# The inverse of the recurrence on one core: doubling steps fused by direction, four array quarters, a pair of PSUM banks for each direction

## The chip, the cores and the metric

One Trainium2 chip, one of its cores. The metric is the device time of one execution in microseconds (us), lower is better. TensorE is called PE, VectorE DVE, ScalarE ACT, GpSimdE POOL and SyncE SP, as in the profile. PE writes its products to PSUM, which has eight banks of 512 fp32 columns on 128 partitions; ACT and DVE read them there.

## What is computed

Two transformer blocks run on 256 tokens of width 1024, in fp32: the first has a retention layer, a gated linear recurrence and two feed-forward layers, the second mixes tokens in three ways at once and ends with a layer that looks up 16384 expert rows. The change touches the token mixing of the second block only: a delta-rule recurrence (RWKV) in both directions of time, and beside it a neighbourhood attention (NA) of 8 heads over the same tokens.

```python
def wkv_scan(state0, r, kk, v, decay, b, k, reverse):
    def step(S, inp):
        r_t, kk_t, v_t, w_t, b_t, k_t = inp
        sa = jnp.einsum('bhij,bhj->bhi', S, kk_t)
        S = S * w_t[:, :, None, :] - sa[..., None] * b_t[:, :, None, :] + v_t[..., None] * k_t[:, :, None, :]
        return S, jnp.einsum('bhij,bhj->bhi', S, r_t)
    return lax.scan(step, state0, (r, kk, v, decay, b, k), reverse=reverse)
```

It runs over 256 context tokens and then over 256 tokens of the sequence, for 4 heads of 64 channels and for both directions (`reverse`).

## The kernel before

All engines run programs written out by hand, in order, with semaphores between them. Nothing is scheduled at run time: an instruction that waits holds up all that stands behind it on its engine.

**The recurrence in chunks.** The 512 tokens are cut into four tiles of 128 (`k` = 0 to 3), and each tile into two chunks of 64. Within a chunk the recurrence is a triangular system, and the kernel inverts its 64x64 matrix for each head and chunk by doubling. A tile and direction (`d`) goes through these items, each for 4 heads: `cum` (running sums of the decay), `tr` (transposes), `ab` and, in the last two tiles, `l` (products of 64x64), `bv`, `lev` (the inverse of the smallest blocks), five levels of `t`, `y`, `xy` (below), `ug` and `mn` (the inverse applied, and the chunk's transfer matrices), `rt` in the last two tiles, and `st`, which carries the state from chunk to chunk and adds to the output.

**A level.** With X the inverse so far, kept transposed (`inv_t`), `t` turns X back with a product by the identity (L2776), `y` multiplies A's part of this level by X (L2781), ACT copies both from PSUM to `inv` and `a_x` (L1345), `xy` multiplies the two (L2787), and DVE subtracts the result from `inv_t` (L2048). Each of the three items is eight fp32 matmuls of 64x64 by 64 columns, four (head pair, parity) times two chunks. The profile counts each fp32 matmul as two records, so an item has 16, and 32 for both directions. Chunk 0 lies on partitions 0 to 63 and chunk 1 on 64 to 127, both as input rows and as output partitions, so that an item works in two of the four 64x64 quarters of PE's array. `ab`, `l`, `mn` and a part of `rt` write each result to both halves of the partitions and work in all four; they use two banks at once (`PAIRED`).

**Neighbourhood attention beside it.** A pair of heads is scored by `ns` (L2656, L2659), DVE takes the row maxima in `nm` (L1990, L1991), ACT the exponentials in `nx` (L1404), PE turns them in `nt` (L2667), ACT copies them, and PE multiplies by the values in `no` (L2680). `ny` normalises eight heads. Other small work on DVE is `bm` (a mask added to the attention's bias), `cv` and `rg`.

**What sets the order.** `rwkv_plan` lists the items of the recurrence with the two directions in turn, and `mixed_plan` puts the NA items at counted places of that list, a head every `NA_APART` items. The items named in `LOCKED` keep their two directions together, so that NA work is never put between them. PE, ACT and DVE each walk the same list. Each item that writes PSUM takes the next of banks 0 to 3 in turn, recurrence and attention alike (`unit`), and waits until the bank's last user has been read (`free_bank`, semaphore `s_free`). For an exponential ACT releases the bank by an increment of its own, once it has seen its result finished (L1407). Banks 5 and 6 hold the products of the state, 4 and 7 outputs that add up.

## Time and profile before

| | us |
|---|---|
| median of three runs | 2109.35 (2107.25 to 2112.37) |
| the profiled execution | 2105.89 |
| its span in the trace | 2104.1 |
| PE busy in the span | 1926.8 (92%) |
| DVE, ACT busy | 1413.4 (67%), 1041.1 (49%) |
| token mixing, first `cum` to the reduction of its output (972.18 to 1173.37 us) | 201.19 |

The mixing lies between a projection and the output projection, and both need it whole. After it come the expert layer's queries and the two passes over its tables. The profile has the span of the whole program in one row for each engine; the mixing is less than a tenth of it, so it is read by stretches of its own.

### The profile page before, as it was taken

The page shows a single profiled execution, that of the slowest core. Times are in us where ns is not written, and L with a number is a line of the kernel's source. Part 1 is how long each engine was busy: PE and PEld are TensorE (multiplying, and loading weights), DVE is VectorE, ACT ScalarE, POOL GpSimd, SP SyncE. Part 2 cuts the span into 40 slices and gives each one's busy share as a digit, 9 for nine tenths or more (in the row PEclk, how much of TensorE's full clock was granted, in tenths as well). Part 3 has the DMA queues.
Part 4 walks back from the last instruction along what each step waited for, and adds up shares of the span by engine and source line. Part 5 has one row for each costly group of instructions (what it writes and reads, how often), then busy time and mean ns, then how long its engine had stood idle before and what let it go on. Part 6 is the DMA issues. An engine that isn't in the chain of part 4 may idle for free.

```text
span 2104.1 us, 40562 instructions
## 1 busy us (share of the span) xinstructions
PE 1926.8 (92%) x15311; PEld 1723.1 (82%) x15311; DVE 1413.4 (67%) x2268; ACT 1041.1 (49%) x2078; POOL 391.4 (19%) x330
## 2 busy tenths in 40 slices
PE   6998899978889999998888769999999999999996
PEld 6875788868879888997767669999999997777775
DVE  5545587777766667325544558998899986666665
ACT  4343443445855444333444334545777765555554
POOL 2202000000100000000000003888666760000000
PEclk9999999999999999999999979999999999999998
DMA  7452556664364785413001554565544446655663
GB/s 272 170 191 90 196 186 227 234 219 139 140 220 156 249 298 201 148 71 59 2 3 43 126 122 111 165 181 152 150 141 141 140 133 189 190 189 189 189 189 130
DMA packets 212577, 333.56 MB, mean 159 GB/s; under 512 B 23494, under 2 KB 140860, under 8 KB 212424
## 3 DMA queue, kind: packets, MB, share of 16 engines
q1 hardware_dynamic: 208888, 320.06, 48.0%
q0 software_dynamic: 3536, 11.34, 1.6%
q8 instruction: 111, 1.82, 0.4%
q14 instruction: 42, 0.34, 0.1%
HBM read 330.26 MB, written 1.08 MB: 157 GB/s over the span
## 4 chain that ended last, share of the span: by engine, by line
PE 70%; DVE 15%; issue 4%; ACT 4%; DMA 2%; PEld 2%; SPq 1%; PEldq 0%; DVEq 0%; POOL 0%; ACTq 0%
PE psum L2345 20%; PE psum L2347 19%; PE psum L2346 19%; PE psum L2952 3%; DVE u_turned L2247 3%; DVE weights_lo L1585 2%; PE psum L2787 1%; PE psum L2776 1%; ACT weights_hi L1104 1%; PE psum L2781 1%; PEld psum L2345 1%; PEld psum L2346 1%; PEld psum L2347 1%; DMA rows<-mods_dram 1%; DVE lru_u L1806 1%
## 5 line engine op out<-in xcount | busy, mean ns | idle before, releaser
L1585 DVE TENSOR_TENSOR weights_lo<-weights,weights_hi 128x1024 fp32r<-128x1024 f32 (+2 forms) x336 | 345.5, 1086 | 272.4 <-ACT weights_hi L1104 267.1
L2345 PE MATMUL psum<-input_hi,weights_hi 128*128 128x256 f32 x1288 | 370.9, 288 | 14.2 <-DVE input_lo L1612 5.2
L1104 ACT ACTIVATE weights_hi<-weights 128x1024 fp32r<-128x1024 f32 (+2 forms) x336 | 289.2, 931 | 177.6 <-PEq L2392 118.0
L1083 POOL TENSOR_TENSOR u_lo<-u_turned,u_hi 128x512 fp32r<-128x512 f32 x256 | 330.7, 1314 | 200.5 <-ACT u_hi L1482 200.5
L2346 PE MATMUL psum<-input_lo,weights_hi 128*128 128x256 f32 x1288 | 367.0, 285 | 0.0
L2347 PE MATMUL psum<-input_hi,weights_lo 128*128 128x256 f32 x1288 | 366.8, 285 | 0.0
L2345 PE MATMUL psum<-input_hi,u_hi 128*128 128x256 f32 x1024 | 296.8, 290 | 6.4 <-POOL u_lo L1083 5.4
L2347 PE MATMUL psum<-input_hi,u_lo 128*128 128x256 f32 x1024 | 290.9, 284 | 0.0
L2346 PE MATMUL psum<-input_lo,u_hi 128*128 128x256 f32 x1024 | 290.7, 284 | 0.0
L2345 PEld LDWEIGHTS psum<-input_hi,weights_hi 128*128 128x128 f32 x1288 | 249.7, 194 | 29.5 <-issue 27.7
L2346 PEld LDWEIGHTS psum<-input_lo,weights_hi 128*128 128x128 f32 x1288 | 249.8, 194 | 0.0
L2347 PEld LDWEIGHTS psum<-input_hi,weights_lo 128*128 128x128 f32 x1288 | 249.6, 194 | 0.0
L2345 PE MATMUL psum<-v_hi,act_hi 128*128 128x512 f32 x512 | 203.7, 398 | 0.0
L2345 PEld LDWEIGHTS psum<-input_hi,u_hi 128*128 128x128 f32 x1024 | 197.5, 193 | 7.2 <-issue 5.8
L2347 PE MATMUL psum<-v_hi,act_lo 128*128 128x512 f32 x512 | 200.2, 391 | 0.0
L2346 PE MATMUL psum<-v_lo,act_hi 128*128 128x512 f32 x512 | 199.8, 390 | 0.0
L2346 PEld LDWEIGHTS psum<-input_lo,u_hi 128*128 128x128 f32 x1024 | 197.7, 193 | 0.0
L2347 PEld LDWEIGHTS psum<-input_hi,u_lo 128*128 128x128 f32 x1024 | 197.3, 193 | 0.0
L1482 ACT ACTIVATE u_hi<-u_turned 128x512 fp32r<-128x512 f32 x256 | 146.9, 628 | 0.0
L2319 DVE TENSOR_TENSOR act_lo<-act_table,act_hi 128x256 fp32r<-128x256 f32 x128 | 54.5, 425 | 133.8 <-ACT act_hi L1557 133.8
L1557 ACT ACTIVATE act_hi<-act_table 128x256 fp32r (+1 forms) x128 | 53.5, 418 | 166.5 <-PE psum L2347 166.2
L2247 DVE STREAM_TRANSPOSE u_turned<-u_rows 128x1024 f32<-128x1024 f32 x100 | 122.9, 1231 | 10.6 <-DMA u_rows<-in_peer_u_dram 9.8
(387 smaller groups left out, 3660.9 us busy)
## 6 DMA issues: line engine op xcount, KB each, us to landing
u_rows<-in_peer_u_dram SPq DMA_DIRECT2D x400, 128.0 KB, 2.5
weights<-in_ffn_w_in_dram SPq DMA_DIRECT2D x44, 1024.0 KB, 7.3
v_rows_even<-in_peer_v_dram SPq DMA_DIRECT2D x64, 512.0 KB, 3.5
v_rows_odd<-in_peer_v_dram SPq DMA_DIRECT2D x64, 512.0 KB, 3.4
weights<-in_ret_w_in_dram SPq DMA_DIRECT2D x24, 1024.0 KB, 7.4
ada_rows_in<-in_ada_w_dram SPq DMA_DIRECT2D x24, 1024.0 KB, 5.2
weights<-in_ffn_w_out_dram SPq DMA_DIRECT2D x44, 512.0 KB, 6.5
u_rows_more<-in_peer_u_dram SPq DMA_DIRECT2D x112, 128.0 KB, 2.6
```

The source lines that it names most:

```text
L1083: nc.gpsimd.tensor_tensor(UTL[:, b, half, :], turned[:, half, :], UTH[:, b, half, :].bitcast(F32), ALU.subtract).then_inc(s_ul[b], 1)
L1104: nc.scalar.activation(whi[:, r, at_], wraw[:, r, at_], ACT.Copy).then_inc(s_whi[r], 1)
L1482: nc.scalar.activation(UTH[:, b, half, :], turned[:, half, :], ACT.Copy).then_inc(s_uh[b], 1)
L1557: nc.scalar.activation(AH[:, j % 2:j % 2 + 1, :], GT[:, bass.ds(4 * i + j, 1), :], ACT.Copy)\
L1585: ins = nc.vector.tensor_tensor(wlo[:, r, at_], wraw[:, r, at_], whi[:, r, at_].bitcast(F32), ALU.subtract)
L1806: chain.done(nc.vector.scalar_tensor_tensor(o, UP[:, 2 * half + q, tap:tap + S], pcol[:, c:c + 1], o, ALU.mult, ALU.add))
L2247: nc.vector.transpose(UT[j % 4].rearrange("p k (c e) -> p c k e", c=4), (UR, UR2)[at_ // 2][:, at_ % 2, :].rearrange("p (c k j) -> p c k j ...
L2319: nc.vector.tensor_tensor(AL[:, b:b + 1, :], GT[:, bass.ds(4 * i + j, 1), :], AH[:, b:b + 1, :].bitcast(F32), ALU.subtract).then_inc(s_as, 1)
L2345: nc.tensor.matmul(o, ah, bh, start=start, stop=False)
L2346: nc.tensor.matmul(o, ah, bl, start=False, stop=False)
L2347: return nc.tensor.matmul(o, al, bh, start=False, stop=stop)
L2952: ins = nc.tensor.matmul(PS[:, 4 + g % 4, x * P:(x + 1) * P], ONE[:, g % 2, 1, x, :], ONE[:, g % 2, 0, x, :], start=True, stop=True)
```

## The change

One item `ty` does a direction's `t` and `y` of a level: sixteen matmuls into two banks, `b` and `b + 1`, chosen by the chunk that the inputs come from, and the output half is that of the head pair, so all four quarters have a matmul in turn. ACT copies the four results with one instruction of 512 columns from both banks into a new tile `a_x_inv` (`YT`), which takes the place of `inv` and `a_x`. `xy` does eight matmuls in four quarters into the two banks, and DVE subtracts from both at once. Direction `d` has banks 2d and 2d + 1 for all its items; NA takes banks 5 and 6 by head, `ns` and `nt` alike (with one more wait, on bank 5 and 6 being free at the start); the state's product moves to bank 2d + 1, and `ab` therefore waits for the state of the tile before. `lev` now stands ahead of `bv`, `l` behind `mn`, `LOCKED` is gone, and `NA_APART` is 11 where it was 13, since the list is shorter.

```diff
-LOCKED = ("t", "y", "xy")
+SECOND_BANK = ("lev",)
...
-        work = ([("cum", 0), ("tr", 0), ("tr", 1), ("ab", 0)] + [("l", 0)] * (k >= 2)
-                + [("bv", 0), ("lev", 0)])
+        work = [("cum", 0), ("tr", 0), ("tr", 1), ("ab", 0), ("lev", 0), ("bv", 0)]
         for n in range(1, 6):
-            work += [("t", n), ("y", n), ("xy", n)]
-        work += [("ug", 0), ("mn", 0)] + [("rt", 0)] * (k >= 2)
+            work += [("ty", n), ("xy", n)]
+        work += [("ug", 0), ("mn", 0)] + [("l", 0), ("rt", 0)] * (k >= 2)
...
-NA_FIRST, NA_APART = 8, 13
+NA_FIRST, NA_APART = 8, 11
...
+def rwkv_bank(k, d, what, n):
+    if k is None:
+        return 5 + n % 2
+    return 2 * d + (n if what in PAIRED else what in SECOND_BANK)
...
-                elif what == "t":
-                    out_of(u, TI[d][:, :, :, :].rearrange("p a b c -> p (a b c)"), src=first(256))
-                elif what == "y":
+                elif what == "ty":
...
-                    out_of(u, YY[d][:, :, :, :].rearrange("p a b c -> p (a b c)"), src=first(256))
+                    b = take(u)
+                    nc.scalar.activation(YT[d][:, :, :, :, :].rearrange("p c a b j -> p c (a b j)"), PS[:, b:b + 2, 0:256],
+                                         ACT.Copy).then_inc(s_free[b], 1)
...
-                    nc.vector.tensor_tensor(flat(XX[d]), flat(XX[d]), squares_(b), ALU.subtract).then_inc(s_free[b], 1)
+                    by_bank = XX[d][:, :, :, :].rearrange("p a b c -> p b a c")
+                    nc.vector.tensor_tensor(by_bank, by_bank, PS[:, b:b + 2, 0:P].rearrange("p b (a c) -> p b a c", a=2),
+                                            ALU.subtract).then_inc(s_free[b], 1)
...
                         evacuated(U("tr", 1))
+                        pe.wait_ge(s_st[d], 2 * k + 1)
...
-                elif what == "t":
+                elif what == "ty":
                     evacuated(U("xy", n - 1) if n > 1 else U("lev"))
-                    for j, ch_ in halves():
-                        ins = nc.tensor.matmul(PS[ch_, b, j * 64:j * 64 + 64], XX[d][ch_, j // 2, j % 2, :],
-                                               SQM[ch_, 16, :], start=True, stop=True)
-                elif what == "y":
                     pe.wait_ge(s_am, 12 * k + (2 * d + 2 if n == 1 else 2 * n + d + 1))
-                    for j, ch_ in halves():
-                        ins = nc.tensor.matmul(PS[ch_, b, j * 64:j * 64 + 64], AM[d][ch_, n % 2, j // 2, j % 2, :],
-                                               XX[d][ch_, j // 2, j % 2, :], start=True, stop=True)
+                    for kind in range(2):
+                        for par in range(2):
+                            for x in range(2):
+                                for c in range(2):
+                                    hp, ch_ = c ^ x, slice(64 * c, 64 * c + 64)
+                                    o = kind * P + par * 64
+                                    left, right = ((AM[d][ch_, n % 2, par, hp, :], XX[d][ch_, par, hp, :]),
+                                                   (XX[d][ch_, par, hp, :], SQM[ch_, 16, :]))[kind]
+                                    ins = nc.tensor.matmul(PS[64 * hp:64 * hp + 64, b + c, o:o + 64], left, right,
+                                                           start=True, stop=True)
                 elif what == "xy":
...
+                    for par in range(2):
+                        for x in range(2):
+                            for hp in range(2):
+                                c, half = hp ^ x, slice(64 * hp, 64 * hp + 64)
+                                ins = nc.tensor.matmul(PS[64 * c:64 * c + 64, b + hp, par * 64:par * 64 + 64],
+                                                       YT[d][half, c, 1, par, :], YT[d][half, c, 0, par, :],
+                                                       start=True, stop=True)
```

Line numbers shift with the change (L2776 and L2781 become L2805, L2787 becomes L2813, L2757 becomes L2778, L2771 becomes L2792, L2766 becomes L2787, L2656 and L2659 become L2676 and L2679, L2667 becomes L2687, L2680 becomes L2700), and the tiles' numbers too.

**PE, third tile, the level in front of which scores stand.** Before, it is the third level; the scores of two heads, then the six items of the level, directions in turn (`a_level_101` is direction 0, `a_level_102` direction 1):

```order
L2656 MATMUL psum<-na_k,na_q 128x512 x2
L2659 MATMUL psum<-na_bias,na_flip 128x256 x2
L2776 MATMUL psum<-masks,inv_t_95 64x64 x8
L2776 MATMUL psum<-masks,inv_t_96 64x64 x8
L2781 MATMUL psum<-inv_t_95,a_level_101 64x64 x8
L2781 MATMUL psum<-inv_t_96,a_level_102 64x64 x8
L2787 MATMUL psum<-a_x_103,inv_97 64x64 x8
L2787 MATMUL psum<-a_x_104,inv_98 64x64 x8
```

Now it is the fifth level; the rows begin with the `xy` of the fourth:

```order
L2813 MATMUL psum<-a_x_inv_101 64x64 x8
L2700 MATMUL psum<-na_v,na_probs_t 64x64 x8
L2813 MATMUL psum<-a_x_inv_102 64x64 x8
L2676 MATMUL psum<-na_k,na_q 128x512 x2
L2679 MATMUL psum<-na_bias,na_flip 128x256 x2
L2805 MATMUL psum<-inv_t_95,a_level_99 64x64 x8
L2805 MATMUL psum<-masks,inv_t_95 64x64 x8
L2805 MATMUL psum<-inv_t_96,a_level_100 64x64 x8
L2805 MATMUL psum<-masks,inv_t_96 64x64 x8
```

The four `t` and `y` items have become two, one for each direction; the scores still stand ahead of a level's first item, and an output product `no` (L2700) now stands between the two directions of an `xy`.

**PE, third tile, from the last transposes to the first level.** Before (`turned_79` and `turned_80` are the two directions, first `ab`, then `l`):

```order
L2743 MATMUL psum<-ident,rho_92 128x128 x2
L2757 MATMUL psum<-turned_79 64x64 x16
L2757 MATMUL psum<-turned_80 64x64 x16
L2757 MATMUL psum<-turned_79 64x64 x16
L2667 MATMUL psum<-ident,na_scores 128x128 x4
L2757 MATMUL psum<-turned_80 64x64 x16
L2680 MATMUL psum<-na_v,na_probs_t 64x64 x8
L2766 MATMUL psum<-z_v,b_t_99 64x64 x8
L2766 MATMUL psum<-z_v,b_t_100 64x64 x8
L2771 MATMUL psum<-masks,a_level_101 64x64 x8
L2771 MATMUL psum<-masks,a_level_102 64x64 x8
```

Now:

```order
L2763 MATMUL psum<-ident,rho_92 128x128 x2
L2778 MATMUL psum<-turned_79 64x64 x16
L2700 MATMUL psum<-na_v,na_probs_t 64x64 x8
L2676 MATMUL psum<-na_k,na_q 128x512 x2
L2679 MATMUL psum<-na_bias,na_flip 128x256 x2
L2778 MATMUL psum<-turned_80 64x64 x16
L2792 MATMUL psum<-masks,a_level_99 64x64 x8
L2792 MATMUL psum<-masks,a_level_100 64x64 x8
L2787 MATMUL psum<-z_v,b_t_97 64x64 x8
L2787 MATMUL psum<-z_v,b_t_98 64x64 x8
```

Both `l` products have left this stretch (they stand behind `mn`), the scores came in between the two `ab` from ahead of the transposes, and `lev` (L2792) has passed `bv` (L2787).

## Rows read from the trace of the kernel before

**Rows 1.** Windows: stretch, us; busy PE, PEld, DVE, ACT, POOL; granted clock; DMA.

```profile
990.18:1014.82 24.64, 22.45 (x556) 19.20 (x552) 11.13 (x25) 10.93 (x27) 0.00 (x0) 1.00 0.02 4
1014.82:1036.19 21.37, 17.79 (x345) 14.15 (x343) 12.63 (x41) 10.53 (x28) 0.00 (x0) 0.92 0.01 2
1036.19:1060.86 24.67, 22.11 (x551) 19.00 (x547) 12.81 (x31) 10.33 (x26) 0.00 (x0) 1.00 0.01 3
1060.86:1085.96 25.10, 19.57 (x425) 16.05 (x427) 13.55 (x44) 10.84 (x28) 0.00 (x0) 0.93 0.01 2
1085.96:1109.54 23.58, 21.35 (x535) 18.36 (x531) 8.57 (x23) 10.40 (x26) 0.00 (x0) 1.00 0.01 3
1109.54:1137.09 27.55, 24.98 (x572) 20.50 (x574) 15.08 (x50) 11.38 (x29) 0.00 (x0) 1.00 0.01 3
1137.09:1161.85 24.76, 21.38 (x536) 18.27 (x531) 9.38 (x25) 10.33 (x26) 0.00 (x0) 1.00 0.23 87
1161.85:1173.37 11.52, 9.87 (x272) 8.73 (x272) 4.70 (x18) 2.63 (x8) 0.00 (x0) 1.00 0.01 3
972.18:1173.37 201.19, 172.17 (x3914) 143.15 (x3913) 99.76 (x280) 84.25 (x217) 0.00 (x0) 0.96 0.04 13
```

**Rows 2.** Chain that ended last: start, us, what; a bare level of the first tile.

```profile
995.17 1.15 PE psum L2776 x32
996.32 0.93 PE psum L2781 x32
997.25 0.10 issue
997.35 0.70 PE psum L2787 x16
998.05 0.02 issue
998.07 0.43 DVE inv_t L2048
998.50 0.14 issue
```

**Rows 3.** Timeline of PE: start, us, products in four quarters, and a wait.

```profile
984.75 0.69 PE L2757 MATMUL psum<-turned 64*64 64x64 f32 x32
1077.39 1.16 PE L2757 MATMUL psum<-turned 64*64 64x64 f32 x64 [2.45 <-ACTq L1407]
1079.07 1.13 PE L2757 MATMUL psum<-turned 64*64 64x64 f32 x32 [0.52 <-DVE b_t L2027]
```

**Rows 4.** Groups by line and shape, whole mixing: busy us, mean ns | idle before.

```profile
L2776 PE MATMUL psum<-masks,inv_t 64*64 64x64 f32 x640 | 24.7, 221 | 2.2 <-DVE inv_t L2048 0.5
...
L1345 ACT ACTIVATE inv<-psum 128x256 f32<-128x256 f32 x40 | 15.4, 384 | 41.2 <-PE psum L2776 40.2
...
L1345 ACT ACTIVATE na_probs_t<-psum 128x512 f32<-128x512 f32 x16 | 9.6, 597 | 9.8 <-PE psum L2667 9.8
...
L2005 DVE TENSOR_TENSOR na_bias<-na_bias,na_columns 128x2048 f32<-128x2048 f32 x2 | 4.6, 2284 | 0.0
```

**Rows 5.** Chain that ended last, second tile: attention's work in the levels.

```profile
1044.53 0.59 PE psum L2667 x4
...
1047.13 0.61 PE psum L2680 x16
1047.75 1.08 PE psum L2787 x32
1048.83 1.06 PE psum L2656 x4
1049.89 1.06 PE psum L2659 x4
```

**Rows 6.** Windows around the falls of the clock, columns as in rows 1.

```profile
1029.00:1031.00 2.00, 0.10 (x5) 0.13 (x9) 1.86 (x7) 1.59 (x5) 0.00 (x0) 1.00 0.00 0
1031.00:1035.00 4.00, 3.91 (x83) 3.67 (x84) 1.82 (x8) 1.21 (x4) 0.00 (x0) 0.57 0.00 0
1051.00:1054.00 3.00, 1.71 (x48) 1.43 (x48) 1.84 (x6) 2.14 (x6) 0.00 (x0) 1.00 0.00 0
```

More of the change, by code:

```diff
@@ L278, in mixed_plan @@
         _, d, _, what, n = item
-        if not (what in LOCKED and d == 1 or what in PAIRED and n == 1):
+        if not (what in PAIRED and n == 1):
             yield from ((None, None, None, *w) for w in waiting)
@@ L299 @@
 UNITS = {k: v[0] for k, v in UNITS.items()}
+def rwkv_bank(k, d, what, n):
+    if k is None:
+        return 5 + n % 2
+    return 2 * d + (n if what in PAIRED else what in SECOND_BANK)
+RW_SPOT, RW_LATER = {}, UNITS["na_out"]
+USES = {b: sum(u % 4 == b for u in range(UNITS["rwkv"])) for b in (0, 1, 2, 3, 5, 6)}
+for _key, _u in RW_UNIT.items():
+    _b = rwkv_bank(*_key)
+    RW_SPOT[UNITS["rwkv"] + _u] = _b, USES[_b]
+    USES[_b] += 1
+USES = {b: n - sum(u % 4 == b for u in range(RW_LATER)) for b, n in USES.items()}
 UNITS["norm_c"] = UNITS["ffn1"] + FFN_UNITS["ffn1"].index(("norm_c", 0))
@@ L315, in unit @@
 def unit(u0, i=0, per=0):
-    return u0 % 4, i * (per // 4) + u0 // 4
+    if u0 in RW_SPOT:
+        return RW_SPOT[u0]
+    return u0 % 4, i * (per // 4) + u0 // 4 + (USES[u0 % 4] if u0 >= RW_LATER else 0)
 def slot(s0, i=0, per=0):
@@ L606, in first_and_second_block @@
         XX = [ring.take(f"inv_t{d}", [P, 2, 2, 64]) for d in range(2)]
-        TI = [ring.take(f"inv{d}", [P, 2, 2, 64]) for d in range(2)]
         BT = [ring.take(f"b_t{d}", [P, 2, 2, 64]) for d in range(2)]
         AM = [scratch.take(f"a_level{d}", [P, 2, 2, 2, 64]) for d in range(2)]
-        YY = [scratch.take(f"a_x{d}", [P, 2, 2, 64]) for d in range(2)]
+        YT = [scratch.take(f"a_x_inv{d}", [P, 2, 2, 2, 64]) for d in range(2)]
         NUG = [scratch.take(f"minus_u_g{d}", [P, 2, 4, 64]) for d in range(2)]
@@ L615, in first_and_second_block @@
         EP = [AM[d][:, :, :, :, :].rearrange("p n a b c -> p (n a b c)") for d in range(2)]
-        EN = [YY[d][:, :, :, :].rearrange("p a b c -> p (a b c)") for d in range(2)]
+        EN = [YT[d][:, 0].rearrange("p a b c -> p (a b c)") for d in range(2)]
         RTt = [ring.take(f"r_turned{d}", [P, 2, 2, P]) for d in range(2)]
@@ L734, in first_and_second_block @@
         s_xload = sem("s_xload")
-        s_full = [sem(f"s_full{b}") for b in range(4)]
-        s_free = [sem(f"s_free{b}") for b in range(4)]
+        s_full = [sem(f"s_full{b}") if b != 4 else None for b in range(7)]
+        s_free = [sem(f"s_free{b}") if b != 4 else None for b in range(7)]
         s_wload = [sem(f"s_wload{r}") for r in range(2)]
@@ L2040, in _ @@
                                             ALU.subtract).then_inc(s_free[b], 1)
-                elif what == "t" and n < 5:
+                elif what == "ty" and n < 5:
                     if n == 1:
@@ L2068, in _ @@
                     for hp in range(2):
-                        ins = nc.vector.scalar_tensor_tensor(SB[d][:, 1 - n, hp, :], PS[:, 5 + d, hp * 64:hp * 64 + 64],
+                        ins = nc.vector.scalar_tensor_tensor(SB[d][:, 1 - n, hp, :], PS[:, 2 * d + 1, hp * 64:hp * 64 + 64],
                                                              PCD[:, t, d, hp, c:c + 1], ZN[d][:, hp, :], ALU.mult, ALU.add)
@@ L2651, in na_scores @@
                 banks = [free_bank(na_unit("ns", i + x)) for x in range(2)]
+                if i == 0:
+                    pe.wait_ge(s_accfree, 8)
                 if h == 0:
@@ L2714, in _ @@
                                 half = slice(64 * par, 64 * par + 64)
-                                ins = nc.tensor.matmul(PS[half, 5 + d, hp * 64:hp * 64 + 64], MN[d][half, c, hp, :],
+                                ins = nc.tensor.matmul(PS[half, 2 * d + 1, hp * 64:hp * 64 + 64], MN[d][half, c, hp, :],
                                                        SB[d][half, n, hp, :], start=True, stop=True)
@@ L2779, in _ @@
                     pe.wait_ge(s_am, 12 * k + (2 * d + 2 if n == 1 else 2 * n + d + 1))
-                    for j, ch_ in halves():
-                        ins = nc.tensor.matmul(PS[ch_, b, j * 64:j * 64 + 64], AM[d][ch_, n % 2, j // 2, j % 2, :],
-                                               XX[d][ch_, j // 2, j % 2, :], start=True, stop=True)
-                elif what == "xy":
-                    evacuated(U("t", n))
-                    evacuated(U("y", n))
-                    for j, ch_ in halves():
-                        ins = nc.tensor.matmul(PS[ch_, b, j * 64:j * 64 + 64], TI[d][ch_, j // 2, j % 2, :],
-                                               YY[d][ch_, j // 2, j % 2, :], start=True, stop=True)
+                    for kind in range(2):
[8 more added lines that the diff above has]
+                                                           start=True, stop=True)
+                elif what == "xy":
+                    evacuated(U("ty", n))
+                    for par in range(2):
[5 more added lines that the diff above has]
+                                                       start=True, stop=True)
```

## Prediction

> **What bounds the kernel now.** I read three views in this order. First the windows over the token mixing, cut where the five doubling levels of a tile begin (first record of L2776) and where they end (first of L2793) [rows 1]. The reader is to see that four stretches of nearly equal length, 24.64, 24.67, 23.58 and 24.76 us, together 97.65 of the mixing's 201.19, are levels, that PE is busy nine tenths of them, and that DVE and ACT are busy less than half. Second the chain of waits through a level that has no attention beside it [rows 2]: `t` of both directions 1.15, `y` of both 0.93 and 0.10 of a gap, `xy` of one direction 0.70, then 0.02, the subtraction on DVE 0.43 and 0.14 until the next `t`: 3.47 us. 2.88 of it is PE with its gap, so the level is bound by PE's own queue, and the copies on ACT are covered by PE working on the other direction. Third the same chain where attention's work stands in a level [rows 5]: it lies on the path with its full length, since PE has no pause to put it in.
>
> Five bare levels are 17.35 us, twenty are 69.4; the other 28.2 of the 97.65 are attention's work and waits, some 7.1 in a tile.
>
> **Part 1, the level (20 of them).** `ab` already works in four quarters, 32 records in 0.69 us [rows 3], the same number that `ty` has for one direction; with two such items back to back 64 records take 1.16, so the second follows 0.47 later. One record takes 0.22 [rows 4], so within an item they are (0.69 - 0.22) / 31 = 0.015 apart, and `xy` with 16 of them takes 0.22 + 15 x 0.015 = 0.45. ACT's new copy has 512 columns; its nearest row is the copy of the same size from one bank, 0.60 [rows 4]. Two banks in one instruction no row shows: from 0.60 to the 0.77 that two copies of 256 columns take at 0.38 each [rows 4]; I take 0.60. The subtraction keeps its size and I leave it at 0.43, the hand-overs at 0.02 after PE and 0.14 towards PE [rows 2]. A direction then goes round in 0.69 + 0.02 + 0.60 + 0.14 + 0.45 + 0.02 + 0.43 + 0.14 = 2.49 us. The other direction runs 0.5 behind it, and PE's four items need only 2 x 0.47 + 2 x 0.24 = 1.42 of those 2.49: the bound changes from PE's queue to the round trip of one direction. 3.47 - 2.49 = 0.98, twenty times: **19.6 us off**.
>
> PE's share of the path is halved, and the level is not, since 1.03 of copy and subtraction, which lay under the other direction or were short before, now stand in the open. The Trainium skill (TensorEngine Tiling (Array Packing), PSUM Bottleneck) says that packing speeds up TensorE but not the reading of PSUM, which can become the limit after it; by PE's work alone the level would fall to half, 1.74, and twenty would give 34.6 where I count 19.6.
>
> **Part 2, attention in the levels.** Its pieces cost PE 0.59 (`nt`), 0.62 (`no`) and 2.12 (two heads' scores), and an item of 32 records that is followed by one of them lasts 1.08 where it otherwise lasts 0.93, so each entry costs 0.15 more [rows 2, 5]. Before, they add in full, and their banks come from the same ring: items wait for an exponential on ACT to give a bank back (one such wait, 2.45 us, is in rows 3). Now attention has banks 5 and 6, and PE has 1.07 us of pause in a level, but pieces stand where the list puts them. I walk PE's queue of the third tile from the first `ty` (0): `nt` between the directions of level 1 delays the second, and `no` behind the last `xy` (issued until 2.78) lasts until 3.40, where a bare level would begin anew at 2.49: +0.91. Levels 2 and 3 are bare. `nt` ahead of level 4 ends 0.28 after that level could begin. `no` goes between the two `xy` of level 4, and the scores behind them end 2.18 after level 5 could begin. Five entries at 0.15 make 0.75. That is 0.91 + 0.28 + 2.18 + 0.75 = 4.1, where 7.1 stood: one `nt` and `no` (1.2) have moved out of the levels, and the waits for banks, some 2, are gone. The tile's levels take 12.45 + 4.1 = 16.6. In the fourth tile the pieces stand otherwise and my walk gives the same 16.6. In the first, `bm` (2.28 us of DVE [rows 4]) stands behind the row maxima and ahead of the last subtraction, where in the level it came from it was covered: +1.7, from 0 to 2.28. In the second, parts of the convolution stand there: +1.1, from 0 to the same 2.28. All four: 66.4 + 2.8 = 69.2 for 97.65: **28.4 us off**, part 1 included.
>
> **Part 3, between the levels.** Here the change both gives and takes. (a) First to second tile (21.37 us [rows 1]): an `nt` and a `no` come in between `ug` and the next `cum`, where PE has no pause, +1.2; a wait for a ring bank ahead of the second `ab` goes, and the scores have moved to that place: -0.7. Sum +0.5. (b) Second to third (25.10): +1.2 as above; the wait of 2.45 ahead of `ab` goes [rows 3], and so do both `l` and their masks on DVE ahead of `lev`: -3.4. Sum -2.2. (c) Third to fourth (27.55): `l` comes in behind `mn`, but the scores leave the place between the two `rt`, and ACT's exponentials no longer stand ahead of the decay's; they stand ahead of the copies of `tr` instead: -1.5. (d) The end (11.52): `l`, its masks, one `nt`, `no` and `ny` now lie between `mn` and `rt`: +1.4. `lev` ahead of `bv` only exchanges two short items. `ab`'s new wait for the state costs nothing: DVE updates the state ahead of all that `ab` hands to it; without that cover it would hold PE, and the attention behind it, for about one DVE step of 0.43 in each of three tiles. One bank pair for each direction makes the second transposes wait for the copy of the first (0.60 + 0.14), which the other direction's transposes cover in part; up to 0.4 in a tile, in the sums above. Part 3 is **-1.8**, from +4 to -8: these sums hang on places in three queues and not on one row.
>
> What follows the mixing waits for its end, so I let the gain pass through: -28.4 - 1.8 = -30.2. The span of 2104.1 becomes 2073.9, the execution of 2105.89 becomes 2075.7, and the median, which lay 3.46 above that execution, 2079.1.
>
> **Rivals.** *The clock falls in the levels.* PE will pause about 0.4 us at a time where it hardly paused before. In this trace the clock fell after two microseconds with 0.10 of PE work (0.57 in the next four), and stayed at full speed over three with 1.71 [rows 6]; the longest pause of my walk is 1.4. At the lower of the two levels (1.2 GHz for 2.4) 32 records took 1.13 for 0.69 [rows 3]: 0.44 more for `ty`, 0.22 for `xy`, 0.66 a level, 13.2 for all: 2092. The Trainium skill (TensorE: Matmul & The Clock Gate, A second HAM failure mode: psum-queue depth-cycling) tells of short idles between groups of matmuls, with banks in turn, under which the clock swung between its two levels; rows 6 speak against it so far.
>
> *The change doesn't do what it says:* `ty` in its new banks runs at two quarters' pace, 1.15 and 0.70 as now, 0.71 more a level: 14.2, so 2093. Against it stands `ab`, which has the same pattern of halves and banks [rows 3].
>
> *Copies and subtractions become the bound.* If a level's two copies, two subtractions and the two masks on DVE ran one behind the other, 2 x 0.60 + 4 x 0.43 = 2.92, it would be 0.43 over 2.49: 8.6 in all, 2088. It is the rule of the bottleneck above in this kernel; they are two engines, though, and each has 1.2 to 1.7 for a level of 2.49.
>
> *The gain is given back later,* by a load that is bound by its own time and not by the mixing's end: half of it, 2094. Against it: the mixing's DMA share is 0.04 [rows 1].
>
> *Slower: PE stays at the low clock through the mixing.* PE's 172.17 us of work [rows 1] less 20 x (6 x 0.47 - 1.42) are 144; at 1.13 / 0.69 = 1.64 times that, 236, against 201.19: +35, 2144. It decides from the point where a third of the stage runs at the low level (144 x 0.64 / 3 = 31); now it is a twelfth, by the mean of 0.96 [rows 1].
>
> **How the numbers follow.** Forecast 2079, chance 0.69, from 2068 (part 3 at -8, the rest a little better) to 2088 (part 3 at +4, the copy at 0.77). Clock in the levels 0.10, two quarters 0.06, copies 0.06, given back 0.04, slower 0.05. The range of 2067 to 2095 leaves out the last and about a seventh of the others. A measurement of this kernel tells 0.2%, some 4 us, from no change: faster 0.92, same 0.03, slower 0.05.
>
> **What would show it.** Right: bare levels of about 2.5 us whose chain runs PE, ACT, PE, DVE; `ty`'s 32 records in 0.69; ACT's copy 0.60; level stretches of 16 to 19 us; no wait for L1407's release in the mixing. Wrong: a granted clock under 1.00 in the levels, copies over 0.7, exponentials or row maxima named as what the levels wait for, or the later stages longer by what the mixing lost.

## The result, and the profile after

The changed kernel takes 2099.39 us, the median of 6 runs from 2097.47 to 2103.30, beside 2110.43 for the kernel before: a ratio of 0.9953, interval 0.9939 to 0.9968. That is 0.47 % where 1.4 % was forecast, and outside the range. The profiled execution took 2097.47, with a span of 2095.4.

The windows over the mixing, cut as in [rows 1] and with the same columns (a level stretch now begins at the first L2805 and ends at the first L2820):

```profile
975.69:994.04 18.35, 14.52 (x157) 9.76 (x158) 12.22 (x29) 6.52 (x18) 0.00 (x0) 0.66 0.00 1
994.04:1014.80 20.76, 16.13 (x529) 12.98 (x529) 9.71 (x22) 8.56 (x17) 0.00 (x0) 0.92 0.02 4
1014.80:1038.91 24.11, 18.74 (x357) 15.15 (x357) 12.12 (x42) 9.94 (x27) 0.00 (x0) 0.93 0.01 2
1038.91:1057.66 18.75, 15.14 (x528) 11.95 (x529) 13.51 (x33) 8.34 (x16) 0.00 (x0) 1.00 0.01 3
1057.66:1084.26 26.60, 20.54 (x360) 16.54 (x362) 12.89 (x43) 10.80 (x29) 0.00 (x0) 0.86 0.01 2
1084.26:1103.57 19.31, 16.22 (x536) 12.84 (x533) 7.59 (x21) 7.89 (x15) 0.00 (x0) 0.93 0.01 3
1103.57:1130.65 27.08, 24.38 (x573) 20.52 (x573) 15.96 (x53) 11.72 (x30) 0.00 (x0) 1.00 0.01 4
1130.65:1147.47 16.82, 14.55 (x529) 11.62 (x529) 7.70 (x21) 8.56 (x17) 0.00 (x0) 1.00 0.25 90
1147.47:1166.00 18.53, 13.82 (x356) 12.45 (x356) 6.79 (x24) 3.12 (x9) 0.00 (x0) 0.91 0.10 37
975.69:1166.00 190.31, 154.04 (x3913) 123.81 (x3913) 98.50 (x280) 75.47 (x177) 0.00 (x0) 0.91 0.04 14
```

The mixing went from 201.19 to 190.31: 10.9 us off, where 30.2 were forecast. The four level stretches are 75.64 together for 97.65. The five stretches around them gave back half of that: 114.7 for 103.5. Mean granted clock 0.91 for 0.96. Behind the mixing nothing was lost: 929.4 us to the end of the span, 930.7 before. Its start is no measure: it came 3.5 us later here (975.69 for 972.18), but two executions of one kernel, e15 and e18, differ there by 3.8 us.

The chain that ended last, through a bare level of the third tile, beside [rows 2]:

```profile
1089.32 0.67 PE psum L2805 x32
1089.99 0.02 issue
1090.01 0.61 ACT a_x_inv L1451
1090.62 0.14 issue
1090.75 0.50 PE psum L2813 x16
1091.25 0.02 issue
1091.27 0.43 DVE inv_t L2065
1091.70 0.09 issue
```

2.47 us for 3.47, and the chain runs PE, ACT, PE, DVE as drawn up ahead. So the level does what it should; what is missing lies elsewhere. Two things stand out. In PE's timeline there are pauses in the middle of an item, with nothing that ended them ("issue"):

```profile
1003.53 0.68 PE L2813 MATMUL psum<-a_x_inv 64*64 64x64 f32 x28 [1.33 <-issue]
1062.95 0.28 PE L2834 MATMUL psum<-minus_u_g,beta 64*64 64x64 f32 x3 [1.13 <-issue]
1151.23 2.49 PE L2820 MATMUL psum<-bv_kappa,inv_t 64*64 64x128 f32 x25 [3.14 <-issue]
```

Eight of them make 7.7 us of this mixing. The kernel before has four, of 2.26, 0.91, 0.95 and 0.69 us, 4.8 in all. The longest is the idle time of [rows 6]:

```profile
1030.90 0.94 PE L2757 MATMUL psum<-turned 64*64 64x64 f32 x32 [2.26 <-issue]
```

Part of it is a wait for a bank: by the chain, the release at L1407 comes 1.04 us before its end.

And in the chain ahead of the first level, PE waits for `a_level` and then has `bv` still to do:

```profile
990.32 0.34 DVE a_level L2000
990.66 0.14 issue
990.80 0.70 PE psum L2792 x16
...
992.42 0.68 PE psum L2792 x16
993.10 0.93 PE psum L2787 x32
994.03 0.01 issue
994.04 0.69 PE psum L2805 x32
```

`bv` (L2787) stands on the chain of all four tiles, 0.93, 0.93, 1.30 and 0.93. PE idled 1.52 ahead of the first of these `lev` (L2792), with no `bv` to put there.

### The profile page after: what moved, and what is told of

Read it like the earlier page. It is cut to its first block, busy times and chain, and to the rows that moved or that the text cites. A ratio compares the mean times of both kernels' runs of the same rounds, so it can differ in the third digit from the quotient of the medians.

```text
span 2095.4 us, 40483 instructions
## 1 busy us (share of the span) xinstructions
PE 1914.4 (91%) x15311; PEld 1708.6 (82%) x15311; DVE 1412.5 (67%) x2268; ACT 1032.9 (49%) x2038; POOL 391.0 (19%) x330
## 3 DMA queue, kind: packets, MB, share of 16 engines
q8 instruction: 111, 1.82, 0.4%
## 4 chain that ended last, share of the span: by engine, by line
PE 72%; DVE 14%; issue 4%; ACT 4%; PEld 2%; DMA 2%; SPq 1%; PEldq 0%; POOL 0%; DVEq 0%; ACTq 0%
PE psum L2363 21%; PE psum L2364 20%; PE psum L2365 20%; PE psum L2979 3%; DVE u_turned L2265 2%; DVE weights_lo L1601 2%; ACT weights_hi L1120 1%; PEld psum L2363 1%; PE psum L2805 1%; PEld psum L2364 1%; PEld psum L2365 1%; DVE lru_u L1822 1%; DMA peer_keys<-in_peer_sub_keys_dram 1%; PE psum L2541 1%; PE psum L2425 1%
```

## Experiments

All runs at a glance; "mixing" is the stretch of the profiled run from the first `cum` to the end of the last state step, with its mean granted clock. The kernel before measured 2106 to 2111 us on the chips used, so ratios are compared, and first those of one chip (e1 to e4, e5 to e8, e9 to e12, e13 to e16, and e17 with e18, shared one each).

| run | edits to the changed kernel | ratio to before | interval | mixing us | clock |
|---|---|---|---|---|---|
| e1 | late load | 0.9942 | 0.9928 to 0.9955 | 190.0 | 0.92 |
| e2 | busy products at lev, tr, ug | 0.9931 | 0.9918 to 0.9945 | 188.0 | 0.95 |
| e3 | attention six items later | 0.9969 | 0.9957 to 0.9981 | 192.7 | 0.91 |
| e4 | old order of bv and l | 0.9924 | 0.9910 to 0.9937 | 186.4 | 0.92 |
| e6 | levels in two quarters again | 1.0016 | 1.0006 to 1.0025 | 199.6 | 0.94 |
| e7 | late, old order, busy at lev, tr, ug | 0.9953 | 0.9938 to 0.9969 | 182.6 | 0.99 |
| e8 | old order, busy at lev, tr, ug | 0.9951 | 0.9935 to 0.9966 | 188.0 | 0.96 |
| e9 | none | 0.9954 | 0.9940 to 0.9967 | 191.4 | 0.91 |
| e10 | late, old order | 0.9892 | 0.9877 to 0.9907 | 180.2 | 0.95 |
| e11 | as e7 | 0.9932 | 0.9919 to 0.9946 | 185.3 | 0.98 |
| e13 | late, bv as before | 0.9927 | 0.9914 to 0.9939 | 186.1 | 0.94 |
| e14 | late, l as before | 0.9945 | 0.9933 to 0.9957 | 186.9 | 0.92 |
| e15 | late, old order, busy at tr, ug | 0.9876 | 0.9861 to 0.9890 | 176.3 | 0.98 |
| e16 | as e10 | 0.9905 | 0.9891 to 0.9919 | 179.0 | 0.95 |
| e17 | old order, busy at tr, ug | 0.9900 | 0.9882 to 0.9918 | 180.8 | 0.96 |
| e18 | as e15 | 0.9878 | 0.9860 to 0.9897 | 178.8 | 0.97 |

e5 and e12 were timed once each and stand in the text. "Late load" and "busy products" are explained with e1 and e2; "old order" is that of `bv` and `l` in the kernel before.

### What four quarters give by themselves (e6)

```
-            work += [("ty", n), ("xy", n)]
+            work += [("t", n), ("y", n), ("xy", n)]
...
-NA_FIRST, NA_APART = 8, 11
+NA_FIRST, NA_APART = 8, 13
```

with the products, copies and subtractions of the kernel before.

> The changed kernel with the levels of the kernel before: t, y and xy as items of their own in two quarters, the two directions in turn, attention 13 apart; bank pairs for each direction, attention's own banks and the order outside the levels stay. Theory (four quarters gain what was forecast for a level, nearly 1 us for each of 20, and more with attention in it; the rest is lost outside): the levels take 23 to 25 us a tile again, the stretches outside keep the length that they have in the changed kernel or are a little shorter for the clock; time 2105 to 2116, 0.998 to 1.003 of the kernel before. Rival (bank pairs and order carry the gain): time 2097 to 2102.

Windows of its level stretches, columns as above:

```profile
996.16:1019.03 22.87, 22.12 (x548) 19.16 (x548) 10.23 (x23) 11.31 (x28) 0.00 (x0) 1.00 0.01 4
1041.71:1065.59 23.88, 21.46 (x550) 18.59 (x547) 10.57 (x26) 10.71 (x28) 0.00 (x0) 1.00 0.01 3
1088.97:1111.16 22.19, 20.79 (x530) 18.08 (x529) 7.30 (x20) 10.44 (x26) 0.00 (x0) 1.00 0.01 3
1140.35:1165.03 24.68, 21.57 (x546) 18.69 (x545) 7.92 (x21) 10.81 (x27) 0.00 (x0) 1.00 0.23 88
```

93.6 us of levels against 75.6: the fused items in four quarters (with one copy for two, and attention two items closer) take 18.0 off the levels, and bank pairs and order gain nothing without them (1.0016). The stretches around the levels are 106.0 here and 114.7 in the changed kernel. So the same code outside the levels lost 8.7 us once the levels were quick. Pauses without a wait make 1.1 here, 7.7 there and 4.8 in the kernel before.

### The pauses in mid-item (e1, e9, e5, e12)

```
             sp.wait_ge(s_nx, NA_STEPS)
+            sp.wait_ge(s_y, 1)
             deep(SLOTS["mix_out"] + 1, W["w_out_2"], 0)
```

> The changed kernel (2099.4 us, 0.9953 of the kernel before), but SyncE loads the second half of the output weights (2 MB) only after TensorE has run its last product of the mixing (a wait for s_y), not after the last exponential. The load is then no longer under way in tile 4's last levels and in ug, where TensorE paused 3.14 us with nothing that it waited for and then ran 4 us at the lower clock. Theory (the pause is TensorE's instructions coming late because the DMA engines are full): the 3.14 us pause at ug of the last tile falls under 0.5 us and the clock stays at 1.00 there; the last stretch (from ug of tile 4 to the end of the mixing, 18.5 us) falls to 12 to 14, the kernel to 2093 to 2096. Rival (the pause belongs to the code at that place, whatever the DMA does): the pause stays between 2 and 4 us, time 2099 or up to 3 us more, since the weights now come later.

The 3.14 us pause is in the last microseconds of that load and just behind it. One-microsecond windows of the changed kernel; the two last columns are the DMA engines' busy share and GB/s:

```profile
1146.00:1147.00 1.00, 1.00 (x48) 0.93 (x44) 0.05 (x1) 0.53 (x1) 0.00 (x0) 1.00 0.99 406
1147.00:1148.00 1.00, 0.66 (x17) 0.41 (x6) 0.70 (x2) 0.00 (x0) 0.00 (x0) 1.00 1.03 426
1148.00:1149.00 1.00, 0.09 (x1) 0.00 (x0) 0.00 (x0) 0.00 (x0) 0.00 (x0) 1.00 1.03 414
1149.00:1150.00 1.00, 0.00 (x0) 0.00 (x0) 0.00 (x0) 0.00 (x0) 0.00 (x0) 1.00 0.01 0
1150.00:1151.00 1.00, 0.00 (x0) 0.00 (x0) 0.00 (x0) 0.00 (x0) 0.00 (x0) 1.00 0.00 0
1152.00:1153.00 1.00, 1.00 (x14) 1.00 (x12) 0.00 (x0) 0.66 (x2) 0.00 (x0) 0.50 0.00 0
```

With the load moved, the timeline of e1 has at that product:

```profile
1150.36 1.74 PE L2821 MATMUL psum<-bv_kappa,inv_t 64*64 64x128 f32 x26 [0.67 <-issue]
```

3.14 became 0.67, and the clock stayed at 1.00 there; the last stretch shrank from 18.5 to 16.1, not to 12 to 14, since another pause of 1.40 came up in it. In the time of the kernel the gain is not separate from none: 0.9942, and the median was over the 2093 to 2096 expected. Two later pairs show the pause again, at one product each: 0.76 with the late load and 3.50 without (e7, e8), 0.89 and 2.53 (e18, e17). In the last pair the five times do not overlap: 2082.40 to 2087.77 with the late load, 2087.98 to 2091.71 without, though the intervals of the ratios do. By the medians of these pairs the late load is worth 1.9 and 4.5 us, though the ratios of e7 and e8 are the same (0.9953 and 0.9951), and what follows the mixing pays nothing for it: from its end to the end of the span 932.3 us in e18, 933.4 in e17.

> The changed kernel as it is, beside the next two on one chip. Ratio 0.994 to 0.997 to the kernel before. Theory (blocks of instructions that arrive late): its pauses without a wait stand at the same products as in its first profile (a_x_inv or na_v in the third level of tile 1, beta,minus_u_g in tile 2, a_x_inv in tile 3, ug and l_t,minus_u_g in tile 4), with other lengths, the one under the weights' load 2 to 4 us. Rival (pauses fall anywhere): other places.

The same kernel paused at the same products in another execution:

```profile
1003.43 0.68 PE L2813 MATMUL psum<-a_x_inv 64*64 64x64 f32 x28 [1.06 <-issue]
1064.61 0.28 PE L2834 MATMUL psum<-minus_u_g,beta 64*64 64x64 f32 x3 [1.12 <-issue]
1151.73 2.83 PE L2820 MATMUL psum<-bv_kappa,inv_t 64*64 64x128 f32 x25 [3.14 <-issue]
```

So the pauses have places, if not always the same length. Are they places of the code, or of a count?

```
                 if what == "cum":
+                    for x in range(63 * (k == d == 0)):
+                        nc.tensor.matmul(PS[0:64, b, 0:64], SQM[0:64, 16, :], SQM[0:64, 16, :], start=True, stop=True)
```

> The changed kernel with 63 products of 64x64 that nobody reads, put ahead of the first product of the mixing. In the traces so far the pauses of TensorE without a wait lie 126 products apart or a multiple of that (251, 631, 1264 between neighbours in the run with the late load), and they stand some 20 to 34 products, and multiples of 126 more, ahead of the end of the mixing's products in the kernel before, the changed one and three variants. Theory (TensorE's instructions arrive in blocks of that size): all pauses move by 63 products, to 80 to 97 and multiples of 126 ahead of the end; the pauses at beta,minus_u_g and l_t of the last tile go, others appear at other lines. Rival (pauses belong to places of the program): they stay at the lines where they were. Time about 2 us more than the changed kernel.

They did not move by 63, and by what was written this spoke for the rival. But the profile shows 126 records for those 63 products, two to a product, and 126 is the distance itself; the run can't tell the two theories apart. e12 has 31 in place of 63.

> The changed kernel with 31 products that nobody reads ahead of the mixing, in place of 63. The 63 were 126 records in the profile (two to a product), so one whole block, and the pauses stayed within 3 records of their products. 31 products are 62 records, about half a block. Theory (instructions arrive in blocks): the pauses now stand about 62 records from their old places, 80 to 97 records and multiples of 126 ahead of the end of the mixing, so not at z_v,k_rel of tile 1, beta,minus_u_g of tile 2 and l_t,minus_u_g of tile 4, where they stood in the changed kernel. Rival (they belong to those places of the program): they stay there.

PE's timeline of e12 around the last two pauses:

```profile
1150.61 0.49 PE L2807 MATMUL psum<-masks,inv_t 64*64 64x64 f32 x7 [3.70 <-issue]
1160.01 0.68 PE L2700 MATMUL psum<-na_v,na_probs_t 128*64 128x64 f32 x15 [0.71 <-issue]
```

They left `ug` and `l_t` for `ty` and attention's output. Counted in records ahead of the first transpose behind the mixing, they stood at 350 and 98 in the changed kernel, at 348 and 96 in e5, at 411 and 159 in e12: both 61 on, for 62 records added. Neighbouring pauses of e12 are 125, 750, 125, 750, 502, 125, 749 and 252 records apart, all multiples of 125 to 126. The times, 2104.91 and 2102.94, are of one run each. The pauses belong to a count of TensorE's records. The page of the profile has a queue for the instructions themselves:

```profile
q8 instruction: 111, 1.82, 0.4%
```

1.82 MB in 111 packets are 16.4 KB each. The trace has the time of every packet, and with it what these pauses wait for. Each of the 148 pauses of 0.2 us or more that the twenty profiles of this case show in the mixing, the kernel before included, ends 1.19 to 1.65 us after a packet of this queue has ended. The pause of 3.14 us lasts from 1148.09 to 1151.23. From 1143.0 to 1148.8 us the DMA view shows the load alone:

```profile
q1 hardware_dynamic: 516, 2.05, 93.3%
```

and from 1148.8 to 1150.0 the end of the load and one packet of instructions:

```profile
q1 hardware_dynamic: 28, 0.05, 10.7%
q8 instruction: 1, 0.02, 5.4%
```

The packet runs from 1148.90 to 1149.94, and TensorE goes on 1.29 later: it was waiting for its instructions. The load makes the packet late, not long. In the nine pauses under a load the packet started up to 1.27 us after TensorE had stopped (in e3 0.03 ahead of that), in the other 139 it had started 0.6 to 2.6 us before TensorE stopped, and no packet of this queue in the mixing took more than 1.5 us.

The Trainium skill (Advanced Engine Details and Errata, ISA Cache) says that instructions are held in lines of 16 KB, 256 instructions. A record with its weight load being two instructions, an estimate from that is 128 records to a line; the distances of 125 to 126 come near it. The Trainium skill (Runtime: NRT & Kernel Launch, Terms) tells of refills in 16 KiB blocks, and the packets' size agrees.

### The order outside the levels (e4, e10, e13, e14, e16)

```
-        work = [("cum", 0), ("tr", 0), ("tr", 1), ("ab", 0), ("lev", 0), ("bv", 0)]
+        work = ([("cum", 0), ("tr", 0), ("tr", 1), ("ab", 0)] + [("l", 0)] * (k >= 2)
+                + [("bv", 0), ("lev", 0)])
...
-        work += [("ug", 0), ("mn", 0)] + [("l", 0), ("rt", 0)] * (k >= 2)
+        work += [("ug", 0), ("mn", 0)] + [("rt", 0)] * (k >= 2)
```

> The changed kernel, but the items outside the levels stand in the order of the kernel before: l behind ab (not behind mn), bv ahead of lev. Four quarters, bank pairs and attention 11 apart stay. Theory (the order outside the levels is worth little; what the stretches between the levels lost against the forecast is clock and pauses): 2097 to 2102. Rival (l behind mn lengthens the stretches behind tiles 3 and 4): the end of the last tile is 1 to 3 us shorter and the stretch from ab to lev longer by no more than 1; time 2094 to 2098. Rival (l ahead of the levels stands in front of the chain of tiles 3 and 4): the kernel is 3 to 5 us slower, 2102 to 2105.

0.9924 and 186.4 us of mixing, though the pause under the load (2.99 in this run) stood in its last level. The first rival came nearest: the end of the last tile is 13.7 for 18.5. With the late load as well (e10 adds that line):

> The changed kernel with the late load of the second half of the output weights and with l and bv where the kernel before had them, without the products that keep TensorE busy. Theory (late load and old order each take something off the mixing): mixing 184 to 187 us, ratio 0.002 to 0.004 under that of the changed kernel on the same chip. Rival (only the clock matters, which the order leaves alone): within 0.001 of it.

0.9892 beside 0.9954 for the changed kernel on the same chip, more than was expected. e16 repeats it:

> Late load and old order of l and bv once more, beside the other three on one chip: ratio 0.988 to 0.991, as it was 0.9892. If it were 0.993 or more, the gain over the changed kernel would not hold.

It held: 0.9905. The chain of e16 shows what the order does in the first tile (L2789 is `bv`, L2794 `lev`, L2807 `ty`):

```profile
985.85 0.41 DVE b_t L2045 x2
986.26 0.14 issue
986.39 0.68 PE psum L2789 x16
987.07 0.48 PE psum L2794 x16
...
989.17 0.86 PE psum L2807 x30
```

From the end of `b_t` to the first `ty` (its first records at 989.10) 2.84 us, against 3.72 in the changed kernel (990.32 to 994.04): PE does `bv` while VectorE makes `a_level`, and `ty` follows `lev` at once. Which of the two moved items counts? e13 swaps `bv` and `lev` alone, e14 moves `l` alone, both with the late load:

> The changed kernel with the late load, and bv ahead of lev as in the kernel before; l stays behind mn. In the changed kernel TensorE waits 1.5 us ahead of the first lev of tiles 1 to 3 for VectorE's a_level, and bv runs 1.1 us on the path behind lev; with bv ahead that wait is filled. Theory (bv behind lev is the larger loss): 1 to 1.5 us off each stretch from the start of a tile to its first ty, and less time at the lower clock; ratio 0.990 to 0.992. Rival (l is the larger one): 0.993 to 0.995.

> The changed kernel with the late load, and l behind ab as in the kernel before; bv stays behind lev, where l now stands in the wait for a_level in tiles 3 and 4. Theory (bv is the larger loss): the end of the last tile 2 to 3 us shorter (16.1 us with the late load alone), of which the stretch ahead of the levels of tiles 3 and 4 gives back part; ratio 0.992 to 0.994. Rival (l is the larger one, two tiles' worth): 0.989 to 0.991.

`bv` alone: 0.9927 and 3.9 us off the mixing of e1, near 4 x 0.88, though its pauses are longer (9.7 us for 7.4); from the end of `b_t` to the first `ty` the chain takes 2.85, 2.85 and 2.84 in its first three tiles, against 3.72, 3.72 and 4.07. `l` alone: nothing in time (0.9945); the end of the last tile fell to 13.2 us, 1.3 of it by shorter pauses, but the stretch ahead of the third tile's levels, where `l` now stands, grew from 26.9 to 29.7. Each gave less than its theory asked for. Together the two gave 0.9905 on the same chip, 0.002 more than `bv` alone, with intervals that touch; why `l` helps only behind `bv` was not settled.

### The clock between the levels (e2, e7, e8, e11, e15, e17, e18)

Products into a bank that the item has just been given, ahead of its wait:

```
+            def keep_warm(what, d, b):
+
+                for x in range(WARM[what][d]):
+                    nc.tensor.matmul(PS[:, b, 0:256], ident[:, :], SQM[:, 0:4, :].rearrange("p n j -> p (n j)"),
+                                     start=True, stop=True)
```

In e2 `WARM = {"lev": (3, 2), "tr": (2, 0), "ug": (1, 0)}`, one number for each direction.

> The changed kernel with products that nobody reads, put on TensorE ahead of its waits in the mixing: three and two of 128x256 ahead of the two lev of a tile (waits of 1.54 and 0.94 us there), two ahead of the first tr (0.7 to 1.0 us), one ahead of the first ug (0.3 to 1.5 us). Theory (the lower granted clock after the waits is what the stretches between the levels lost): the mean granted clock of the mixing goes from 0.91 to 0.96 or more and the mixing from 190.3 us to 182 to 186, the kernel to 2091 to 2096. Rival (the stretches are bound by VectorE's and ScalarE's operations, the clock is a by-product): clock up, mixing 189 to 191, time 2098 to 2101. Rival (the clock falls because of the pauses without a wait, which these products don't fill): clock as before, time 2099 to 2103.

Clock 0.95, mixing 188.0 with a pause of 3.61 in it; 0.9931, two thousandths under the changed kernel with intervals that overlap. The theory asked for more. Then with the other edits (`"tr": (2, 1)`):

> The three edits together: second half of the output weights loaded after the mixing, products that nobody reads ahead of the waits of lev, tr and ug (one more ahead of direction 1's tr), and l and bv where the kernel before had them. Alone they gave ratios of 0.9942, 0.9931 and 0.9924 to the kernel before, the changed kernel 0.9953. Theory (the losses add up, each from another place): 0.989 to 0.991, mixing 180 to 184 us. Rival (the clock's losses overlap, and the late load costs later what it saves): 0.991 to 0.994.

> As the run with all three edits, but the weights are loaded when the changed kernel loads them (after the last exponential). Theory (the load makes TensorE's instructions late for 3 us, which the mixing pays): a pause of 2.3 to 3.6 us in the last tile, and 2 to 4 us over the run with all three edits. Rival (what the late load saves in the mixing it costs behind it): the same time within 1.5 us.

The profiled run of e7, 2088.9, was the shortest of its five; the median was 2095.8, ratio 0.9953, and e8 came out the same. Beside the changed kernel on one chip:

> The kernel with all three edits once more, now beside the changed kernel on one chip. Theory (its profiled mixing, 182.6 us at a mean clock of 0.99, is what the median run has): ratio 0.003 to 0.005 under that of the changed kernel on the same chip. Rival (that profile was a lucky run, the median run loses clock elsewhere): within 0.002 of it.

0.9932, 0.0022 under, nearer the rival: 0.004 over e10, the same kernel without the busy products, though the clock is 0.98 for 0.95. Ahead of `lev` the wait is now filled by `bv`, so five products of about 0.5 us (three took 1.56 in e2) delay the chain there. Hence e15, with none at `lev`:

> Late load and old order of l and bv, with products that nobody reads ahead of the first transposes (two for direction 0, one for direction 1) and ahead of the first ug (one), but none ahead of lev. Theory (the lower clock between the levels costs some us by itself): mean clock of the mixing 0.97 or more for 0.95, and 0.001 to 0.002 under the ratio without these products on the same chip. Rival (the lower clock there costs little, since VectorE and ScalarE set the pace): same ratio, or up to 0.002 over it for the products' own time.

0.9876 beside 0.9905 for e16 on the same chip, intervals apart. The stretch from the second to the third tile's levels and the whole mixing, of e16:

```profile
1050.96:1078.23 27.27, 21.34 (x444) 17.28 (x444) 13.85 (x46) 11.77 (x31) 0.00 (x0) 0.94 0.01 3
973.06:1152.01 178.95, 147.41 (x3913) 118.62 (x3913) 98.33 (x279) 75.13 (x177) 0.00 (x0) 0.95 0.01 3
```

and of e15:

```profile
1055.15:1079.64 24.49, 21.08 (x451) 16.70 (x450) 13.62 (x45) 11.33 (x29) 0.00 (x0) 1.00 0.01 2
978.02:1154.29 176.27, 150.44 (x3946) 119.92 (x3945) 98.98 (x279) 75.12 (x177) 0.00 (x0) 0.98 0.01 3
```

27.27 became 24.49 (24.49 again in e18, 27.26 in e10) with the clock at 1.00. A pause of 1.40 went from that stretch too, since the added records move the blocks' edges. Over the whole mixing the pauses fell from 5.8 to 2.3 us, more than the 2.7 us that it gained. So the kernel is faster, but the gain can be that of the pauses, and how much of it is the clock's is not shown.

That the clock costs time between the levels, e12 shows: behind its added products it has the changed kernel's code, and its stretch from the first to the second tile's levels ran at full clock,

```profile
1018.69:1040.88 22.19, 16.98 (x356) 13.35 (x357) 12.12 (x42) 9.96 (x27) 0.00 (x0) 1.00 0.01 2
```

where the changed kernel took 24.11 at 0.93, neither with a pause of 0.2 us: 1.9 us for that stretch.

> Old order of l and bv and products that nobody reads ahead of tr and ug, but the weights loaded when the changed kernel loads them. Theory (instructions that come late under the load cost 2 to 4 us): a pause of 2.5 to 4 us in the last tile, ratio 0.001 to 0.002 over that of the version with the late load on the same chip. Rival (the mixing gains, but what follows it then waits for the weights): same ratio within 0.0005.

> The fastest version once more (late load, old order of l and bv, busy products ahead of tr and ug): ratio 0.986 to 0.990, 0.9876 before; it beats the changed kernel (0.9953, 0.9954) if its interval ends under 0.994.

e18 repeats e15: 0.9878, 2085.69 us, which beats both kernels. e17 is told of with e1.

### Attention's place (e3)

```
-NA_FIRST, NA_APART = 8, 11
+NA_FIRST, NA_APART = 14, 11
```

> The changed kernel with attention's steps six items later (first scores ahead of the first ty, not between the two ab; 11 apart as before). Theory (between the two ab the scores' row maxima stand ahead of direction 1's a_level on VectorE and cost some 1.7 us in tiles 2 and 3): the stretches from the end of the state step to the first ty are 1 to 2 us shorter in tiles 1 to 3, while the level that now holds the scores is not over 1 us longer; kernel 2094 to 2098. Rival (the row maxima cost the same wherever they stand, now inside a level): time 2098 to 2102.

Not faster than the changed kernel: 0.9969 beside 0.9953 and 0.9954, with intervals that overlap. The levels fell to 68.0 us (15.6, 19.7, 14.7, 18.1), the stretches around them rose to 124.7. The rival holds: what the levels shed, the stretches around them took up, and 2.4 us more.

## Why the prediction missed

**Part 1, the level: right.** 2.47 by the chain for 2.49. Term by term 0.67, 0.61 for the copy, 0.50, 0.43; `ty` keeps the pace of `ab`, and the copy of two banks costs what one of one bank does. The limit is the round trip of one direction, not TensorE's own work; by that alone it would have been 1.74. The Trainium skill's rule (TensorEngine Tiling (Array Packing), PSUM Bottleneck) led to expect such a limit, and the trace agrees: copy and subtraction are 1.04 of the 2.47.

**Part 2, 28.4 off the levels: 22.0.** The sum had no term for pauses and none for the clock. The fourth tile, with neither, took 16.82 for 16.6; the second, with pauses of 0.47 and 0.24, 18.75 for 17.7. The third took 19.31 for 16.6, with a pause of 0.86 and a clock of 0.93; the first 20.76 for 18.3, with one of 1.33 and 0.92. So the prices of `bm` and of attention's pieces were about right. The waits for L1407's release, 9.8 us of the mixing before, are gone as forecast.

**Part 3, -1.8 between the levels: +10.8**, and 0.35 more ahead of the first level. This is the step that failed.

- "`lev` ahead of `bv` only exchanges two short items" counted the items and not the wait that `bv` had covered: 0.88 in each tile, 3.9 us off the mixing when undone (e13). It is in (a), (b) and (c) below.
- (a) was to be 21.9 and was 24.1. In e12, at full clock, the same code took 22.2.
- (b) was to be 22.9 and was 26.6, with a pause of 1.13 and a clock of 0.86; with the 0.88 of `bv` that leaves 1.7 us, whose cause was not measured by itself.
- (c) was to be 26.0 and was 27.1, most of it `bv`.
- (d) was to be 12.9 and was 18.5: 3.5 of it pauses (3.14 and 0.39, where the kernel before had 0.69), and 1.65 more because `ug` and `mn` then ran at a clock of 0.50 (5.4 us for 3.7). What is left is 13.4, so `l` behind `mn` cost about what was forecast.

The claim that the longest pause would be 1.4 us rested on the waits between engines alone; the trace that the prediction read already had one of 2.26 without a releaser.

**What no term had** is TensorE's supply of instructions. The mixing has the same records before and after, 3914 and 3913, and quicker levels ask for them sooner: 2178 records in 97.65 us of levels before, 2122 in 75.64 now. The pauses were 1.1 us with the slow levels of e6 and 4.8 in the kernel before; they are 7.7 and, in e9, 8.6 in the changed kernel. The full-rate load of 2 MB makes one of them 3 us. Measured from the kernel before, their growth is 3 to 4 us, not 7.7: they are one of three causes, beside `bv` and the clock that falls behind waits and pauses.

**The rivals.** The clock did fall, in two of four level stretches (0.92 and 0.93), but behind a pause of 1.33 in the first tile and behind the waits ahead of the levels in the third, not from the short waits inside a level: the second and fourth tile's levels have the same waits and stayed at 1.00. What it cost between the levels is known for (a), 1.9 us by e12, and for the end, 1.65; not for the rest. Two quarters' pace, copies as the bound, a gain given back later, and TensorE at the low clock throughout did not come. `ab`'s new wait for the state cost nothing, as forecast.

Ahead of all edits the forecast stood at a ratio of 0.986 (2079.1 by 2109.35), the changed kernel at 0.9953, and with the order, the load and the busy products at 0.9876 and 0.9878: four fifths of the gap closed, by edits of which the forecast had neither the load nor the busy products. The levels of e15 are still 74.1 us for 69.2, with pauses of 1.6 us in them; the rest is open.

## What to carry to other kernels

When a change makes one engine's queue faster, price the supply of its instructions as well: many small products in a short time run into the edges of instruction blocks, and a full-rate load beside them makes those pauses long. Before an item is moved, ask what wait it was covering, not only how long it takes. Products that nobody reads cost their own length ahead of a wait that other work already fills (e11 against e15). Where they went with a gain (e15), they had also moved the edges of the blocks: an edit that adds records moves the pauses, so look at both before the gain is put down to the clock.

## What was not expected of the hardware

TensorE pauses 0.2 to 1.7 us in mid-item at distances of multiples of 125 to 126 records, at the same products in both executions of the changed kernel. Each of the 148 pauses of 0.2 us or more ends 1.19 to 1.65 us after a 16 KB packet of instructions has ended. Where 2 MB of weights came in at some 400 GB/s the packet started late, and the pause was 2.3 to 3.7 us, in nine profiles of kernels with four quarters; with the load moved away the same edges cost 0.5 to 0.95. After the 3.14 us the granted clock was 0.50 for three microseconds, so `ug` and `mn` paid a second time: without the pause their chain took 5.4 us, in the kernel before 3.7.
